# Scores of an attention head: the low-part matmuls as two 64-row tiles side by side

### What is the reference?

```python
z = jnp.einsum('bhqd,bhkd->bhqk', qi, k).astype(jnp.float32) * scale
```

### What was edited?

The high part of q still meets all 128 rows, high and low of K. The low part of q now meets the 64 high rows of K alone: its product with the low part of K, the smallest of the four, is left out. For that the keys of the second half (blocks 4 to 7) stand with high and low rows exchanged, so that the high rows of the two halves of keys lie in different halves of the partitions, and the order of the four matmuls is by part first, so that the two 64-row matmuls of a head stand one behind the other. They write different PSUM banks.

```diff
+        def key_rows(s, h):
+
+            return even_rows((s + h) % 2)
...
# ScalarE, kturn
-                        rows = even_rows(s)
-                        dst = keys_at(rows, u, s, b)
+                        rows, high = even_rows(s), key_rows(s, b // 4)
+                        dst = keys_at(high, u, s, b)
...
# VectorE, kturn
-                        rows, other = even_rows(s), even_rows(1 - s)
-                        dst = keys_at(other, u, s, b)
-                        hi = keys_at(rows, u, s, b).bitcast(F32)
+                        rows, high, low = even_rows(s), key_rows(s, b // 4), key_rows(1 - s, b // 4)
+                        dst = keys_at(low, u, s, b)
+                        hi = keys_at(high, u, s, b).bitcast(F32)
...
-                            ins = nc.vector.scalar_tensor_tensor(out=dst, in0=src, scalar=gain_of(u, 1)[rows, :], in1=hi,
+                            ins = nc.vector.scalar_tensor_tensor(out=dst, in0=src, scalar=gain_of(u, 1)[high, :], in1=hi,
...
# TensorE, scores
-                    for h, wh in ((0, w - HALF), (1, HALF)):
-                        place, at = KPLACE[u, i, h]
-                        for part in range(2):
-                            ins = nc.tensor.matmul(psS[:, (h + 1) * HALF - wh:(h + 1) * HALF], qst[:, part, i, :],
-                                                   kst[:, place, at:at + wh], start=(part == 0), stop=(part == 1))
+                    for part in range(2):
+                        for h, wh in ((0, w - HALF), (1, HALF)):
+                            place, at = KPLACE[u, i, h]
+                            rows = slice(0, P) if part == 0 else key_rows(i % 2, h)
+                            ins = nc.tensor.matmul(psS[:, (h + 1) * HALF - wh:(h + 1) * HALF], qst[rows, part, i, :],
+                                                   kst[rows, place, at:at + wh], start=(part == 0), stop=(part == 1))
```

### What does the profiler show before the change?

How to read it: one execution, slowest core, us unless ns; L and a number is a source line. 1 busy time by engine, 2 the same in 40 slices (tenths; PEclk the granted TensorE clock), 3 DMA queues, 4 the chain that set the end, 5 groups by cost and what they waited for, 6 DMA issues and landing times.

```text
span 380.0 us, 6153 instructions; the slowest of 8 cores (375.9 to 380.0 us)
## 1 busy us (share of the span) xinstructions
PE 366.7 (97%) x2102; PEld 312.6 (82%) x2102; DVE 252.9 (67%) x486; ACT 258.8 (68%) x514; POOL 120.1 (32%) x154
## 2 busy tenths in 40 slices
PE   7899998999999999999999999999999989999995
PEld 4678767999999988888887888888888879898973
DVE  3434377665666866768685655689567977886873
ACT  4465799945556987557677555588576979676861
POOL 1011101022022043453452322353242318924373
PEclk9999999999999999999999999999999999999999
DMA  6979987510011510611187441148415593414461
GB/s 146 292 256 234 279 238 224 137 28 29 28 30 40 133 49 12 170 48 28 39 189 182 123 104 56 57 96 254 149 55 141 136 257 92 124 65 123 175 195 56
DMA packets 23902, 48.19 MB, mean 127 GB/s; under 512 B 2672, under 2 KB 3264, under 8 KB 23872
## 3 DMA queue, kind: packets, MB, share of 16 engines
q1 hardware_dynamic: 21968, 42.35, 40.4%
q10 hardware_dynamic: 1872, 5.44, 5.5%
q0 software_dynamic: 32, 0.01, 0.1%
HBM read 47.23 MB, written 0.56 MB: 126 GB/s over the span
## 4 chain that ended last, share of the span: by engine, by line
PE 70%; DMA 13%; DVE 7%; ACT 5%; issue 2%; SPq 1%; POOL 0%; POOLq 0%; ACTq 0%; DVEq 0%
PE ps L1392 37%; PE ps L1439 6%; PE ps L1410 6%; PE ps L1482 5%; PE ps L1507 5%; DMA rawkv<-xT 4%; PE ps L1491 4%; PE ps L1528 3%; DMA rb<-xn 2%; PE ps L1452 2%; DMA wraw<-w_kv 2%; DMA wraw<-w_qg 2%; PE ps L1424 2%; DMA wraw<-w_kvf 2%; DVE wkv L1144 1%
## 5 line engine op out<-in xcount | busy, mean ns | idle before, releaser
L1392 PE MATMUL ps<-wkv,xs 128*128 128x512 f32 (+2 forms) x1002 | 226.0, 365 | 4.5 <-DVE wkv L1144 2.9
L1392 PEld LDWEIGHTS ps<-wkv,xs 128*128 128x128 f32 x1002 | 167.2, 188 | 33.3 <-DVE wkv L1144 3.9
L850 POOL TENSOR_TENSOR kmr<-kms,mhalf 128x4 f32<-128x4 f32 x26 | 28.1, 1081 | 55.7 <-DVE kms L1159 55.7
L1144 DVE TENSOR_TENSOR wqg<-wraw,wqg 128x512 fp32r<-128x512 f32 x48 | 36.4, 759 | 9.7 <-ACT wqg L950 8.7
L1439 PE MATMUL ps<-wqg,xs 128*128 128x512 f32 x144 | 41.8, 402 | 0.8 <-DVE wqg L1144 0.8
L1269 DVE TENSOR_TENSOR pt<-ps,pt 128x512 fp32r<-128x512 f32 (+1 forms) x42 | 26.8, 641 | 19.6 <-ACT pt L1088 19.0
L1088 ACT ACTIVATE pt<-ps 128x512 fp32r<-128x512 f32 (+1 forms) x42 | 23.2, 558 | 22.4 <-PE ps L1491 22.3
L1144 DVE TENSOR_TENSOR wkv<-wraw,wkv 128x512 fp32r<-128x512 f32 (+1 forms) x51 | 35.0, 714 | 3.8 <-ACT wkv L950 3.5
L1191 DVE SCALAR_TENSOR_TENSOR kst<-ps,cst,kst 64x256 fp32r<-64x256 f32 x52 | 25.1, 483 | 18.2 <-ACT kst L1034 17.2
L950 ACT ACTIVATE wqg<-wraw 128x512 fp32r<-128x512 f32 x52 | 32.4, 628 | 5.7 <-PE ps L1439 3.3
L950 ACT ACTIVATE wkv<-wraw 128x512 fp32r<-128x512 f32 (+1 forms) x55 | 32.6, 627 | 2.6 <-DMA wraw<-w_kv 2.2
(11 more groups left out here) (141 smaller groups left out, 517.8 us busy)
## 6 DMA issues: line engine op xcount, KB each, us to landing
wraw<-w_qg SPq DMA_DIRECT2D x48, 256.0 KB, 5.1
wraw<-w_kv SPq DMA_DIRECT2D x39, 256.0 KB, 3.8
wraw<-w_o SPq DMA_DIRECT2D x24, 256.0 KB, 4.7
rawkv<-xT SPq DMA_DIRECT2D x15, 256.0 KB, 8.0
rb<-decay_scratch ACTq DMA_DIRECT2D x7, 512.0 KB, 4.8
wraw<-w_kvf SPq DMA_DIRECT2D x8, 260.0 KB, 6.3
z<-xn SPq DMA_DIRECT2D x4, 512.0 KB, 8.1
rb<-xn SPq DMA_DIRECT2D x4, 512.0 KB, 7.2
```

The costliest lines, as they stand in the source:

```text
L850: nc.gpsimd.tensor_tensor(kmr[:, i % 4, :], kms[:, :], mhalf[:, 0:HU], ALU.pow).then_inc(s_kmr, 1)
L1144: nc.vector.tensor_tensor(lo, shaped(chunk_raw(c), lo), hi.bitcast(F32), ALU.subtract).then_inc(s_wlo, 1)
L1392: ins = nc.tensor.matmul(ps[:, at, 0:w0], xk, wkv[:, k, w, 0:w0], **flags)
```

### What were the times without the change?

| | before |
|---|---|
| time, median of 3 runs | 380.52 us (379.24 to 421.75) |
| profiled execution, span of its slowest core | 380.0 us |
| granted TensorE clock, that core | 1.000 |
| PE busy | 366.7 us, 97% |
| PEld busy | 312.6 us, 82% |
| DVE / ACT busy | 252.9 us, 67% / 258.8 us, 68% |
| chain that ended last, by engine | PE 70%, DMA 13%, DVE 7%, ACT 5% |
| chain, line of the scores (`L1482`) | 5% |
| `L1482` PE, 96 matmuls | 25.0 us busy |

### Faster or slower?

The edit cost 1.1% of the run time.

The changed kernel takes 384.22 us (median of 4 runs, 383.12 to 385.2) against 379.88 us before: a ratio of 1.0106, with a 95% interval of 1.0072 to 1.0141. It is slower by 1.1%, about 4.0 us. The profile shown is of one execution, with a span of 383.0 us on its slowest core, which is another core than before and had a granted clock of 0.995 where that one had 1.000.

The account below looks back on a forecast made before the run. The prediction took TensorE to bound the kernel, busy for 97% of the span. It summed 380.5 - 4.4 (pairs side by side) + 0.5 (transfer waits) + 2.4 (tile changes) = 379.0 us, between 375.5 and 385.0.

Parts of the forecast that it names:

- TensorE bounds the kernel and scores lie on the path: Whole kernel: TensorE busy 97% of the span; of 4.9 us saved in the scores matmuls, about 4.4 us on the path.
- The exchanged rows cost ScalarE and VectorE nothing: Eviction of key tiles: same number and size of tiles written, only to exchanged rows, so no cost.
- The pairs run side by side and save 0.23 us in a full head: Scores matmuls: 0.23 us saved per full head, 3.7 us over 16; with 1.2 us from band heads, 4.9 us at most.
- the 0.15: Band heads of the scores: a narrow 128-column matmul takes about 0.15 us, hidden by the pair, 8 x 0.15 = 1.2 us.
- 0.05 us for each of 48 changes of tile: Scores matmuls on TensorE: each change between full and split array allowed 0.05 us, 2.4 us for 48.
- The strongest way to slower: Each tile change waits 0.17 us, then loads weights openly for 0.19: 12.4 us more, 392.9 us; over 2% slower given 0.09.
- 0.5 us lost in waits for transfers: Chain of waits: some 0.5 us of the saving vanishes in waits for transfers, like the 7.81 us for w_kv.

### Why was the prediction wrong?

The main cause of the outcome: each change between 128-row and 64-row matmuls costs TensorE 0.20 us, because the weight load of the new tile isn't started under the matmul ahead. There are 48 of them, 9.5 us, and the pairs that run side by side give back only 4.6 us. The forecast was slightly faster, 379.0 us, and the kernel became slower by 1.1%; that 384.22 us still lies between 375.5 and 385.0 is due to the width of the range and not to the mechanism. With the low part of q over all 128 rows again, and all else of the change kept, the kernel took 380.42 us against 380.84 us before, ratio 0.9998 (0.9971 to 1.0025). With both low matmuls of a head in the same half of the array, so that no pair runs side by side, it took 389.47 us. With the pair issued twice, at the same number of changes, it took 390.61 us, and with the two halves of the keys one after the other, which makes four changes per head and no pair, 396.35 us.

A step here is the time from the start of one matmul to the start of the next, and a loss is what a head takes more than before, from its first matmul to the second of the next line.

Point by point:

- TensorE bounds the kernel and scores lie on the path: right. The losses summed over the heads were 4.9 us in the change, 9.5 with both low matmuls in one half, 10.6 with the pair twice and 18.0 with four changes per head, and the times rose by 4.0, 8.5, 9.6 and 16.2 us, 0.8 to 0.9 of them. The prediction had put 4.4 of 4.9 us, 0.9, on the path. It read all 24 heads there; the chain before lists 18 of them whole, and 18.2 us of the line.
- The exchanged rows cost ScalarE and VectorE nothing: right. Their busy times went from 258.8 and 252.9 us to 259.8 and 252.5, and the variant that keeps the exchange alone has the time of before.
- The pairs run side by side and save 0.23 us in a full head, 4.9 us together, 4.4 on the path: the mechanism is right, the size nearly. The two start 3 ns apart, and a kernel with both in one half of the array was slower than the change by 1.16% of the time, 4.4 us. Counted in steps the saving was 9.5 - 4.9 = 4.6 us. A BAND head saves 0.392 - 0.279 = 0.11 us and not 0.15: the 0.77 us from which the 0.15 came is the longest of these heads on that core, and the median of all before is 0.69 us.
- 0.05 us for each of 48 changes of tile, 2.4 us: this is the step that failed. A change costs 0.20 us, four times that. The small price leaned on the one odd shape in the trace before, matmuls with a 64-column stationary tile, which come and go without a stop. The text itself said that they are no split of rows, and no row stood behind the 0.05. These are their weight loads in the profile before, with the loads of the full matmuls behind them:

```profile
148.54 0.48 PEld L1468 LDWEIGHTS ps<-tri,fhl 128*64 128x64 f32 x4
...
148.95 1.23 PEld L1392 LDWEIGHTS ps<-wkv,xs 128*128 128x128 f32 x6
```

Their first matmul starts at 148.77 us, the next full one at 149.00 us. Both groups of loads start under the matmul ahead, with no idle time shown before them, and so they are the wrong witness. With 0.20 us in place of 0.05 the prediction's own sum gives 380.5 - 4.4 + 0.5 + 9.6 = 386.2 us, slower and no longer faster. With the counted 4.6 us for the pairs and 0.9 of the net on the path it is 9.5 - 4.6 = 4.9 us, 4.4 us in the time, 384.3 us from 379.88; 384.22 us was measured. That they agree so closely is luck, as the ratio gives 4.0 us.
- The strongest way to slower, 0.36 us per change and 392.9 us: the mechanism was the right one, but its size was nearly twice too large. The kernel with both low matmuls in one half shows the parts, as each step stands by itself there. Of the 0.17 us for which a matmul goes on behind its step, 0.09 are waited for: the step into the 64 rows grows by 95 ns (232 to 327), the step out by 88 (235 to 323). And the load in the open makes the step behind it longer by 107 ns (231 to 338) and 106 (229 to 335), and not by its own 0.188 us. Together that is 396 ns for two changes, 0.20 us each.
- 0.5 us lost in waits for transfers: not shown. The wait of 7.81 us for w_kv stood in the chain of one core alone before, and no run isolates such a loss. The idle time of TensorE, span less busy time in the profiled executions and averaged over the cores, was 10.6 us before and 9.4 us after, but also 9.3 us with the low part over all 128 rows again, at the time of before.

The Trainium skill, page "TensorEngine Tiling (Array Packing)", section "Tiling Modes", says that changing the tiling mode, and not just the tile, drains the engine, and that different tiles can load weights and multiply in parallel. This case agrees with both: 0.20 us for each change, with the new tile's load started 0.325 us into a matmul whose record is 0.397 us long, and 64-row matmuls 3 ns apart. The Trainium skill, page "TensorE: Matmul & The Clock Gate", Part 3, puts about 4 ns between the starts of packed matmuls; 3 ns were read here.

### What carries over to other kernels?

Tiles side by side paid too little here because one pair alone stood between two changes of tile. A pair of 512-column matmuls gives back 0.228 us and going there and back costs 0.40 us, so one pair per visit loses 0.17 us, and by the same numbers, as an estimate, two pairs of useful work would gain about 0.06 us. When a change makes its own line cheaper in the profile, read the step into it and the first two steps behind it as well: there the weight loads come into the open. And before a new tile shape is priced by an old one, look in which dimension the old one is odd.

### What did the runs show of the hardware that was not expected?

- A 64-column stationary tile on all 128 rows costs no stop (its loads start under the matmul ahead, 0.23 us before its first matmul), while a tile of 64 rows costs 0.20 us each way. Whether the columns would behave so if two such tiles were used side by side was not tried.
- The cost of a change is nearly the same in both directions, 95 + 107 = 202 ns into the 64 rows and 88 + 106 = 194 ns out of them, and doesn't depend on which half of the array is used (397 ns for two changes in the heads of either half). Four changes in a head cost twice as much, 788 ns.
- In the change the load of the 64-row tile starts 0.325 us after the full matmul ahead of it starts, whose record is 0.397 us long: the load waits for all of it but the last 0.07 us. The recorded end is modelled, so how empty the array is by then is not shown.
- In the profile's "idle before" the cost carries the name "issue", 7.7 us in 24 places, with no engine to blame. "Issue" on the weight loads next to a change of tile shape was, here, the wait of the new tile's load for the matmul ahead.
